# Sixteen places instead of fourteen for raw feed-forward weight chunks, and the second input chunk in halves

**Profile.** The page is one execution under the profiler, slowest core; times in us unless marked ns, Lnnn a source line. Parts: engine busy times, 40 slices in busy tenths (PEclk is TensorE's granted clock), DMA queues, the critical chain, the costliest instruction groups (busy, mean ns, idle before and its releaser), DMA issues.

```text
span 810.8 us, 10257 instructions; the slowest of 8 cores (804.7 to 810.8 us)
## 1 busy us (share of the span) xinstructions
PE 786.4 (97%) x4403; PEld 557.2 (69%) x4403; DVE 486.2 (60%) x391; ACT 424.7 (52%) x378; POOL 31.2 (4%) x49
## 2 busy tenths in 40 slices
PE   6999999999999999999999999999999999999995
PEld 6999989887888878964425666666666666665553
DVE  4773343524433425311347888888888888877785
ACT  5932243414335316223137767777776777757665
POOL 0020000011000010100100000000000000000001
PEclk9999999999999999999999999999999999999998
DMA  8865567376332455999998999999999999999994
GB/s 253 298 202 158 156 180 206 95 194 206 134 145 84 162 181 229 320 304 341 307 292 310 312 342 342 342 342 322 344 346 346 318 343 346 343 321 344 336 342 130
DMA packets 35376, 215.18 MB, mean 265 GB/s; under 512 B 5043, under 2 KB 5622, under 8 KB 16244
## 3 DMA queue, kind: packets, MB, share of 16 engines
q1 hardware_dynamic: 32964, 204.56, 75.9%
q0 software_dynamic: 2224, 9.70, 4.0%
q10 hardware_dynamic: 144, 0.27, 0.1%
HBM read 212.75 MB, written 1.78 MB: 265 GB/s over the span
## 4 chain that ended last, share of the span: by engine, by line
PE 74%; DMA 17%; ACT 3%; DVE 3%; SPq 1%; issue 1%; POOL 0%; DVEq 0%; ACTq 0%
PE psum L619 19%; PE psum L621 19%; PE psum L620 18%; PE psum L685 5%; DMA w_raw_high_place<-in_w_gate 4%; DMA w_raw_low_place<-in_w_up 4%; DMA tab<-in_w_down 4%; PE psum L627 4%; DMA general<-in_cache_kT 2%; DMA general<-in_xT 2%; PE psum L634 2%; PE psum L655 2%; SPq L580 1%; PE psum L1183 1%; DVE w_lo L592 1%
## 5 line engine op out<-in xcount | busy, mean ns | idle before, releaser
L592 DVE TENSOR_TENSOR w_lo_in<-w_raw,w_hi_in 128x1536 fp32r<-128x1536 f32 (+4 forms) x59 | 93.8, 1597 | 152.2 <-ACT w_hi_in L587 152.0
L587 ACT ACTIVATE w_hi_in<-w_raw 128x1536 fp32r<-128x1536 f32 (+4 forms) x59 | 78.8, 1342 | 133.7 <-PE psum L621 59.7
L619 PE MATMUL psum<-w_hi_in,inputs_split 128*128 128x384 f32 (+4 forms) x432 | 148.4, 344 | 0.1
L620 PE MATMUL psum<-w_hi_in,inputs_split 128*128 128x384 f32 (+4 forms) x432 | 145.2, 336 | 0.0
L621 PE MATMUL psum<-w_lo_in,inputs_split 128*128 128x384 f32 (+4 forms) x432 | 145.0, 336 | 0.0
L619 PEld LDWEIGHTS psum<-w_hi_in,inputs_split 128*128 128x128 f32 (+2 forms) x432 | 76.7, 177 | 18.6 <-issue 15.4
L619 PE MATMUL psum<-w_hi,h_high_part 128*72 128x512 f32 x220 | 87.1, 396 | 1.9 <-DVE w_lo L592 1.6
L621 PE MATMUL psum<-w_lo,h_high_part 128*72 128x512 f32 x220 | 86.6, 394 | 0.0
L620 PE MATMUL psum<-w_hi,h_low_part 128*72 128x512 f32 x220 | 86.4, 393 | 0.0
L620 PEld LDWEIGHTS psum<-w_hi_in,inputs_split 128*128 128x128 f32 (+2 forms) x432 | 76.8, 178 | 3.0
L621 PEld LDWEIGHTS psum<-w_lo_in,inputs_split 128*128 128x128 f32 (+2 forms) x432 | 76.7, 178 | 3.1
(11 more groups left out here) (301 smaller groups left out, 1174.3 us busy)
## 6 DMA issues: line engine op xcount, KB each, us to landing
w_raw<-in_w SPq DMA_DIRECT2D x45, 768.0 KB, 6.8
general<-in_w_up SPq DMA_DIRECT2D x14, 1024.0 KB, 20.1
general<-in_w_gate SPq DMA_DIRECT2D x13, 1024.0 KB, 23.9
general<-in_w_down SPq DMA_DIRECT2D x11, 1024.0 KB, 23.3
w_raw<-in_w_down SPq DMA_DIRECT2D x8, 1024.0 KB, 24.3
w_raw_high_place<-in_w_gate SPq DMA_DIRECT2D x7, 1024.0 KB, 16.4
w_raw_high_place<-in_w_down SPq DMA_DIRECT2D x7, 1024.0 KB, 31.3
w_raw_low_place<-in_w_down SPq DMA_DIRECT2D x7, 1024.0 KB, 23.2
```

The source lines that it names most:

```text
L587: act.activation(w_hi[split_slot(i)][:, x], raw[raw_slot(i)][:, x], ACT.Copy).then_inc(whi_done, 1)
L592: dve.tensor_tensor(w_lo[split_slot(i)][:, x], raw[raw_slot(i)][:, x], w_hi[split_slot(i)][:, x].bitcast(F32), ALU.subtract).then_inc(wlo_ ...
L619: pe.matmul(out, a_hi_, b_hi_, start=first, stop=False, skip_group_check=True)
L620: pe.matmul(out, a_lo_, b_hi_, start=False, stop=False, skip_group_check=True)
```

**Starting point.**

| | us |
|---|---|
| median of 3 runs | 810.84 |
| lowest, highest | 809.88, 813.87 |
| the profiled execution: its own time | 812.98 |
| its span on the slowest core (core 3) | 810.8 |
| spans of the eight cores | 804.7 to 810.8 |

**Reference program.**

```python
def layer(x, kv_buf, pool_buf, gla_s0, pos0, ...):
    h = rmsnorm(x, norm1_g)
    proj = jnp.einsum('btd,de->bte', h, w_in)          # 2048 -> 5136 columns
    qa, ka, va, ub, qc, kc, vc, rc, ga = jnp.split(proj, points, axis=-1)
    ...                                                # A: windowed attention, B: pooling, C: gated linear attention
    mix = jnp.concatenate([out_a, out_b, out_c], axis=-1)
    x = x + jnp.einsum('btm,md->btd', mix, w_o)        # 2048 x 2048
    h2 = rmsnorm(x, norm2_g)
    f = jax.nn.silu(jnp.einsum('btd,df->btf', h2, w_ffn_gate)) * jnp.einsum('btd,df->btf', h2, w_ffn_up)
    x = x + jnp.einsum('btf,fd->btd', f, w_ffn_down)   # D_FF = 5632
    return x, ka, va, new_pool, S_new.astype(x.dtype)
```

**Patch.** Two places are added to the feed-forward rotation: number 23, which lies over the end of the split parts of the input projection and the queries of the gated linear attention and is waited for with `qk_done`, and number 24, which lies over the mixer output, the output gates and the decode inputs, waited for with `h2l` (the fourth low part of h2). `RAW_FF` has 16 entries, so a place comes back after 16 chunks. The raw ring, the split parts and the new place are laid out as one row of seven places, and the feed-forward's split pairs take places 2 to 5 of it. The loads of places 16 and 17 wait for one more input chunk. Three semaphores are merged into others. The second input chunk, whose transfer was already made of two halves, is now issued as one half ahead of the fifth piece of x and one behind it, and its halves are split after the fourth and the sixth piece of x instead of both after the sixth.

```diff
-RAW_FF = (6, 11, 10, 12, 7, 21, 9, 8, 22, 20, 13, 4, 3, 5)
+FF_FIRST = (20, 13, 5)
+RAW_FF = (6, 11, 10, 12, 7, 21, 9, 8, 22, 23, 20, 13, 4, 3, 24, 5)
...
-    if i < N_FFN0 + 3:
-        return RAW_O[i - N_IN] if i < N_FFN0 else RAW_O[i - N_FFN0]
-    return RAW_FF[(i - N_FFN0 - 3) % len(RAW_FF)]
+    if i < N_FFN0:
+        return RAW_O[i - N_IN]
+    i -= N_FFN0
+    return FF_FIRST[i] if i < len(FF_FIRST) else RAW_FF[(i - len(FF_FIRST)) % len(RAW_FF)]
...
+        with nc.sbuf_tensor("w_places", [P, 7 * 2048], F32) as places_all:
+            places = [places_all[:, 2048 * i:2048 * i + 2048] for i in range(7)]
+        with nc.sbuf_tensor("w_split_places", [P, 7 * 2048], F32R) as split_all:
+            split_places = [split_all[:, 2048 * i:2048 * i + 2048] for i in range(7)]
...
-        with nc.sbuf_tensor("w_raw_split_place", [P, 2, RING], F32) as split_place:
-            raw_more = [split_place[:, r, 2048 * i:2048 * i + 2048] for i in (1, 0) for r in range(2)]
-        hi_ring = sb("w_hi", [P, RING], F32R)
-        lo_ring = sb("w_lo", [P, RING], F32R)
+        raw_more = places[2:6]
+        sb("w_hi_and_lo", [P, 2 * RING], F32R)
+        qc = sb("gla_queries", [P, CK])
...
+        extra = sb("w_raw_extra", [P, 2048])
+        with nc.sbuf_tensor("w_raw_mix_place", [P, 2048], F32) as mix_place:
+            raw_mix = mix_place[:, 0:2048]
         mix_whole = sb("mix", [P, KT, MINE])
-        extra = sb("w_raw_extra", [P, 2048])
         rc = sb("output_gates", [P, CV])
+        x_whole = sb("decode_inputs", [P, KT, DEC])
...
-        w_hi += [hi_ring[:, 0:2048], hi_ring[:, 2048:4096], hi_more]
-        w_lo += [lo_ring[:, 0:2048], lo_ring[:, 2048:4096], lo_more]
-        raw += raw_more + [extra, gen[:, 7888:9936], gen[:, 9936:11984]]
+        w_hi += [split_places[4], split_places[2], hi_more]
+        w_lo += [split_places[5], split_places[3], lo_more]
+        raw += raw_more + [extra, gen[:, 7888:9936], gen[:, 9936:11984], places[6], raw_mix]
...
-            elif raw_slot(i) in (16, 17):
-                sp.wait_ge(w_used, N_IN - 1)
-            elif raw_slot(i) in (18, 19):
+            elif raw_slot(i) in (16, 17, 18, 19):
                 sp.wait_ge(w_used, N_IN)
+            elif raw_slot(i) == 23:
+                sp.wait_ge(qk_done, 3)
+            elif raw_slot(i) == 24:
+                sp.wait_ge(h2l, 4)
...
                 a, b = X_PIECES[i]
+                if i == 4:
+                    load(sp, 1, 0)
                 sp.dma_start(x_st[:, a:b, :], xT_in[:, a:b, :]).then_inc(x_in[i], 16)
                 if i in (1, 2, 3):
                     load(sp, 0, i)
-                if i in (4, 5):
-                    load(sp, i - 3)
+                if i == 4:
+                    load(sp, 1, 1)
+                if i == 5:
+                    load(sp, 2)
...
-                if k in (5, 7):
-                    split_high(act, 1 if k == 5 else 2)
+                if k in (3, 5):
+                    high_part(act, 1, k // 4)
+                if k == 7:
+                    split_high(act, 2)
...
-                if k in (5, 7):
-                    split_low(dve, 1 if k == 5 else 2)
+                if k in (3, 5):
+                    low_part(dve, 1, k // 4)
+                if k == 7:
+                    split_low(dve, 2)
```

More of the change, by code:

```diff
@@ L220, in build @@
         pool_mem = sb("pooling_memory", [P, max(2048, TA + NPOOL * (PBUF + OWN + PBUF + DEC + MINE + P))])
-        qc = sb("gla_queries", [P, CK])
         rtok = sb("scales_by_token", [P, 8])
+        extra = sb("w_raw_extra", [P, 2048])
+        with nc.sbuf_tensor("w_raw_mix_place", [P, 2048], F32) as mix_place:
+            raw_mix = mix_place[:, 0:2048]
         mix_whole = sb("mix", [P, KT, MINE])
-        extra = sb("w_raw_extra", [P, 2048])
         rc = sb("output_gates", [P, CV])
+        x_whole = sb("decode_inputs", [P, KT, DEC])
         ebl = sb("chunk_decays", [DK, HC, 3])
@@ L228, in build @@
         eps_c, ones = small[:, 14:15], small[:, 15:16]
-        x_whole = sb("decode_inputs", [P, KT, DEC])
         GW = 13192
@@ L366, in build @@
         rstd_done = sem("scales_done")
-        raw_in = [sem(f"raw_in{i}") for i in range(23)]
+        raw_in = [sem(f"raw_in{i}") for i in range(25)]
         edge_in = [sem(f"first_or_last_part_in{n}") for n in range(4)]
@@ L430, in build @@
         qk_ev = sem("own_transposed_copied")
-        am_z = sem("own_scores_zero")
         am_mm = sem("own_scores_done")
-        am_done = sem("own_scores_masked")
+        am_done = sem("own_scores_zero_and_masked")
         gla_in = sem("gla_state_and_gains_in")
@@ L450, in build @@
         x1_done = sem("residual_added")
-        x1_sq = sem("residual_squares_done")
+        x1_sq = sem("residual_squares_and_rms_done")
         n2 = sem("norm2_gained")
-        n2_rms = sem("norm2_rms_done")
         n2_rs = sem("norm2_scale_done")
@@ L580, in load @@
                 sp.dma_start(raw[raw_slot(i)][:, x], chunk_src(i)[:, x]).then_inc(arrived(i, n)[0], 16)
-        act_at, dve_at = [1], [1]
+        act_at, dve_at = [2], [2]
         def high_part(act, i, n):
@@ L1226, in _ @@
             pe.wait_ge(gla_in, 32)
-            pe.wait_ge(am_done, 1)
+            pe.wait_ge(am_done, 2)
             for h in range(HC):
@@ L1523, in _ @@
             act.wait_ge(x1_sq, 1)
-            act.activation(small[0:MINE, 12:13], small[0:MINE, 12:13], ACT.Sqrt, bias=eps_c[0:MINE], scale=1.0 / D).then_inc(n2_rms, 1)
+            act.activation(small[0:MINE, 12:13], small[0:MINE, 12:13], ACT.Sqrt, bias=eps_c[0:MINE], scale=1.0 / D).then_inc(x1_sq, 1)
             def silu(j):
@@ L1752, in _ @@
             dve.wait_ge(w_used, N_IN)
-            dve.memset(am[0:MINE], 0.0).then_inc(am_z, 1)
+            dve.memset(am[0:MINE], 0.0).then_inc(am_done, 1)
             dve.wait_ge(am_mm, 1)
-            dve.wait_ge(am_z, 1)
+            dve.wait_ge(am_done, 1)
             dve.copy_predicated(am[0:MINE], C("upto_own", MINE).bitcast(I32).unsqueeze(1).to_broadcast([MINE, HC, MINE]),
@@ L1809, in _ @@
             split_low(dve, N_FFN0 + 4)
-            dve.wait_ge(n2_rms, 1)
+            dve.wait_ge(x1_sq, 2)
             dve.reciprocal(small[0:MINE, 12:13], small[0:MINE, 12:13]).then_inc(n2_rs, 1)
```

**Outcome.** Change in run time: -0.46%.

| | before | after |
|---|---|---|
| median of 9 runs each, us | 810.84 | 807.32 |
| lowest, us | 809.21 | 806.87 |
| profiled execution, its own time | 812.98 | 807.23 |
| its span on the slowest core (core 3 in both) | 810.8 | 805.2 |
| spans of the eight cores | 804.7 to 810.8 | 799.7 to 805.2 |

The ratio is 0.9954, 95% interval 0.9940 to 0.9968: faster by 0.46%, or 3.7 us. The comparison leaves disturbed runs out.

The account below looks back on a forecast made before the run. The prediction took TensorE first and the transfers later to bound the feed-forward, with 2.8 us of late waits as ceiling there. Of 3 us of stream recovered, 2.5 reach the end: 810.8 - 2.5 = 808.3 us, range 805.5 to 811.8.

Parts of the forecast that it names:

- The stream limits only late, and both limits lie close together: Feed-forward: TensorE is the tighter engine first, the transfers later; both limits end within about 3 us of each other.
- 2.8 us of waits are the ceiling: Late feed-forward: TensorE's waits on splits, 1.9 + 0.9 us, cap what an earlier stream can bring there.
- the 1.1 us that TensorE idles in 430 to 450 us: Around the norm: a part of this TensorE idle was claimed as possible gain beside the late waits on splits.
- 3 us of stream are recovered, of 4.5: At 420 to 450 us: DMA idles 4.5 us; filling the hole, less 1.5 us of new gap, recovers 3 us.
- The 1.5 us that the late opening of place 24 was to give back: Place 24 opens at 431.3 us, 2.6 us later than the issue it replaces; about 1.5 us return as a gap.
- 2.5 us reach the end: Kernel end: of 3 us of stream recovered, an estimated 2.5 us shorten the kernel's time.
- The halved second input chunk counts nothing, as the squares of the last input pieces hold the end of that stage: Input stage: halving acts on 0.35 us of TensorE idle in 16 to 20 us; unmoved squares hold the end; counted nothing.

**Why the prediction was right, and which of its terms were too small.**

The prediction was 808.3 us with 805.5 to 811.8; 807.32 us was measured. The direction and the place were right. That the number came within 1.0 us is in part luck: the ceiling that the prediction set, 2.8 us of waits, lies below the measured 3.5 us, and a faster stream, which stood in none of its steps, came on top.

The main cause of the gain is that the stream of weights no longer runs dry between the output projection and the feed-forward: the core's DMA engines idled for 3.75 us of the 30 us around the norm (mean of the cores) and now idle for 0.3, and that much more of the weights is on hand at the end, where TensorE used to starve. With sixteen places in use but the twelve loads around the norm held back to their old times the ratio to the kernel before was 0.9994 (0.9983 to 1.0006); with the places alone, the second input chunk as before, it was 0.9959 (0.9942 to 0.9976), within the intervals the whole of the change's 0.9954. (These and the other varied kernels ran on a second chip, on which the kernel before took 817.4 us; their ratios are to that.)

Why an idle microsecond of the transfers at 430 us costs something at 750 can be estimated from the rates: 132 chunks of 1.05 MB at 341.9 GB/s take 405 us, TensorE's own stage 367 us. The stream is the slower of the two, TensorE lives off the lead that the stream has built before the stage, and what the stream loses early the lead lacks at the end.

**"The stream limits only late, and both limits lie close together": right.** On the second chip, with eight chunks loaded by half, about 12 us less of stream and otherwise the kernel before, the feed-forward stage (from h2's last low part to the last matmul) fell to 367.0 us and no further. On the first chip the changed kernel has 367.0 us on all eight cores, the kernel before 371.0 to 373.8. So there the change brought TensorE to its own length of the stage, but with next to nothing to spare: on core 3 the last piece of the last chunk is split at 795.05 us and its first product starts at 795.55, and the transfer of that chunk is still on the chain that ended last.

**"2.8 us of waits are the ceiling": this term was too small by half.** The prediction took the ceiling from the list of TensorE's waits from 690 to 800 us, 2.8 us in six waits on core 3. The stage of that core shortened from 372.5 to 367.0 us, 5.5 us. The matmul count tells the same: 377 records in 90 us before and 399 after, 22 x 90 / 399 = 5.0 us of lost issue. Added up from start to start, the matmuls of 512 columns on core 3 from 690 us on come 5.9 us later than at an even distance before and 0.9 us after, again about 5 us; in 450 to 690 us it is 1.55 us in both. Of the 1.1 us that TensorE idles in 430 to 450 us, part of which the prediction added, nothing came back (18.90 us busy of 20 on both). The reason why the list shows so little stands in the timeline of TensorE before (start us, length us, what):

```profile
736.24 0.39 PE L620 MATMUL psum<-w_hi,h_low_part 128*72 128x512 f32 x1
736.47 0.39 PE L621 MATMUL psum<-w_lo,h_high_part 128*72 128x512 f32 x1
736.80 0.45 PE L619 MATMUL psum<-w_hi,h_high_part 128*72 128x512 f32 x1
...
741.96 0.40 PE L620 MATMUL psum<-w_hi_more,h_low_part 128*72 128x512 f32 x1
742.19 0.40 PE L621 MATMUL psum<-w_lo_more,h_high_part 128*72 128x512 f32 x1
742.77 0.43 PE L619 MATMUL psum<-w_hi,gated_split 128*72 128x512 f32 x1 [0.18 <-DVE w_lo L592]
```

Matmuls start 0.23 us apart but each is drawn 0.39 us long. At 742.77 the start comes 0.58 us after the one before it, 0.35 us late, and 0.18 us of that are shown as idle. At 736.80 it is 0.10 us late and nothing is shown. So a wait ahead of these matmuls is listed about 0.17 us too short, and one under that is not listed. The Trainium skill, in Perfetto Trace Analysis, section "Tensor Engine Instruction (MATMUL, LD_WEIGHTS)", says that the profiler estimates a matmul's end from the instruction's size and an SBUF delay, and that the time is a model; this trace agrees, with 0.39 us drawn and 0.23 us between starts.

**"3 us of stream are recovered, of 4.5": right in kind, a little low.** On core 3 the idle fell from 4.5 to 0.7 us, 3.8 recovered. The 1.5 us that the late opening of place 24 was to give back were too much: less than 0.7 us are left in the whole stretch. That place 24, over the mixer output, is the weaker of the two held: with it as the only new place the ratio was 0.9999 and 3.6 us of idle stayed, while place 23 alone, open before 406 us, gave 0.9971 and left 0.3.

**"2.5 us reach the end": too small, for the two reasons above.** 3.5 us between the medians, 3.7 by the ratio. In the profiled executions core 3, the slowest in both, gained 5.6 us. That is more than the medians differ, as the profiled execution of before took 812.98 us, 2.1 us over its median. Three cores that reached the feed-forward 427 to 428.5 us into the kernel before had the shortest stages (371.0 to 371.5 us) and core 3, later still, had 372.5; that a usual run's slowest core starves less than that is likely, but no second trace of before on this chip shows it.

**"The halved second input chunk counts nothing, as the squares of the last input pieces hold the end of that stage": right.** TensorE's idle in 16 to 20 us went from 0.35 to 0.07 us on core 3, and it was given back before 42 us. Before and after, core 3 in 32 to 42 us:

```profile
32.00:42.00 10.00, 8.42 (x69) 8.06 (x67) 9.86 (x5) 9.14 (x6) 0.00 (x0) 1.00 0.66 235
```

```profile
32.00:42.00 10.00, 7.62 (x51) 7.41 (x50) 9.86 (x5) 9.09 (x6) 0.00 (x0) 0.83 0.61 221
```

TensorE is 1.58 us idle there before and 2.38 us after, waiting for a low part that VectorE makes only behind the sum of the squares. VectorE, before and after:

```profile
31.89 2.40 DVE L1581 TENSOR_TENSOR general<-general 128x2144 f32<-128x2144 f32 x1 [1.07 <-ACT general L1319]
34.20 1.75 DVE L592 TENSOR_TENSOR w_lo_in<-w_raw,w_hi_in 128x1536 fp32r<-128x1536 f32 x1
```

```profile
31.96 2.39 DVE L1595 TENSOR_TENSOR general<-general 128x2144 f32<-128x2144 f32 x1 [1.07 <-ACT general L1329]
34.27 1.75 DVE L598 TENSOR_TENSOR w_lo_in<-w_raw,w_hi_in 128x1536 fp32r<-128x1536 f32 x1
```

The low part of the third chunk starts 0.77 us earlier after (20.68 against 21.45 us), but this one, of the fourth, starts 0.07 us later. Behind the wait the granted clock is at the lower of its two levels (1.2 instead of 2.4 GHz) for a stretch in the kernel after, which makes the mean of the window 0.83; four of the eight cores show this 0.83 within 32 to 52 us in the kernel before too, so it is not a mark of the change. On both kernels core 3 starts h2's last low part at the same time, 429.75 and 429.71 us. With the halves, the layout and the merged semaphores but fourteen places the ratio was 1.0002 (0.9983 to 1.0020).

**What was in no step: the rate of the stream.** In 450 to 690 us, with the DMA share at 1.00, the cores moved 339.1 GB/s before and 341.9 after in the mean. 2.8 GB/s x 240 us is 0.67 MB or 2.0 us of stream, beside the 3.5 us recovered around the norm. Whether the change causes this is open: on the other chip the same two kinds of kernel gave 337.8 (sixteen places) and 336.6 (fourteen), and 336.8 with sixteen places and the loads held back. There the kernel with the new places still starved (stage 372.5 us) and gained the same 0.4%. That its kernel before takes 817.4 us and not 810.8 fits the slower stream but isn't shown by a trace of it. What more there is to have on that chip the kernel with eight half chunks shows: 808.4 us and a stage of 367.1, about 5 us of stage less than with the new places.

**What to carry to other kernels.**

When an engine and the transfers that feed it are both full for hundreds of microseconds, look for a hole in the stream ahead of that stretch: here 3.5 us filled at 420 to 450 us shortened the waits behind 690. A new buffer is worth what it lets go out *before* the hole. The place that opened after the hole gave nothing measurable by itself (0.9999), and neither did a ring of sixteen whose loads around the hole went out as late as before (0.9994). To size the ceiling, count matmuls per stretch or take the distance of their starts; here the list of waits of the pipelined engine, 2.8 us, was little more than half of the 5.0 us lost.

**What the runs showed of the hardware that was not expected.**

- TensorE's length of the feed-forward stage is the same to 0.1 us on all eight cores of the changed kernel (366.98 to 367.08 us); all the spread of the cores' ends (799.7 to 805.2) arises ahead of it, where h2's last low part starts at 424.2 to 429.7 us.
- With the DMA share at 1.00 the rate per core differed by chip and run: 341.9 and 339.1 GB/s on one chip, 336.6 to 337.8 on the other. Where the stream limits, a per cent of rate over the 367 us of the stage is by estimate worth 3.7 us, as much as the whole change. The Trainium skill, in HBM Reference, section "Specifications (TRN2)", gives an effective bandwidth of about 358 GB/s for a core when both of a pair stream; the measured rates lie 4.5 to 6% below.
